# The dt projection of a hybrid decoder layer, computed token-major instead of feature-major

## The edit

`dt` is computed with the roles swapped: 128 tokens of `xnT` are what TensorE holds, and the 16 columns of `wdt` stream past them, 8 such matmuls for each of 16 chunks of tokens and 8 for the decode tokens. The result has tokens on the partitions. The bias is now a broadcast 128x16 tile and is added by VectorE; softplus works on 128x256 and on 16x16. The transposes, the barrier and the separate memory scope are gone, and the buffers of the xBC loop have memory of their own.

```diff
@@ -222,7 +222,7 @@
         c_d = sb("c_d", [128, 1024], F32)
         c_alog = sb("c_alog", [128, 16], F32)
         c_a = sb("c_a", [128, 16], F32)
-        c_dtb = sb("c_dtb", [16, 1], F32)
+        c_dtb = sb("c_dtb", [128, 16], F32)
         c_cwx = sb("c_cwx", [128, 12, 4], F32)
         c_cbx = sb("c_cbx", [128, 12], F32)
         c_cws = sb("c_cws", [128, 8, 3], F32)
@@ -251,7 +251,7 @@
         ycat_ssd = sb("ycat_ssd", [128, 8, TT], BF16, S1)
         us_tok = sb("us_tok", [NS, 1024], BF16, S1)
         xs_T = sb("xs_T", [128, 12, NS], F32, S1)
-        dts_T = sb("dts_T", [16, NS], F32, S1)
+        dt_s = sb("dt_s", [NS, 16], F32, S1)
         S2 = es.enter_context(ExitStack())
         xnT = S2.enter_context(nc.sbuf_tensor("xnT", [128, 8, TT], BF16, side="right"))
         xnT_b = [Buf(xnT) for _ in range(5)]
@@ -382,44 +382,52 @@
             load_wtile = make_wring(ph, "a")
             stx_b = [sb("p2st%d" % j, [3, 128], F32, ph) for j in range(2)]
             stx_d = [P.dsem() for _ in range(2)]
-            phdt = ph.enter_context(ExitStack())
-            dtT = sb("dtT", [16, TT], F32, phdt)
-
-            wdt = sb("wdt", [128, 8, 16], BF16, phdt)
+            wdt = sb("wdt", [128, 8, 16], BF16, ph)
             d_wdt = P.dsem()
             P.dma("pool", [(wdt.t[:], w_dt)], d_wdt, W=[wdt])
-
-            def dt_consume(nb, pb, c0, n):
-                P.op("act", lambda e: e.activation(out=dtT.t[:, c0:c0 + n], in_=pb.t[0:16, 0:n], func=AF.Identity,
-                                                   bias=c_dtb.t[:, 0:1], scale=1.0), R=[pb, c_dtb], W=[dtT])
-            fm_matmul(wdt, xnT, xnT_b, banks, bstate, dt_consume, mcols=16)
-            sp_a = sb("sp_a", [16, TT], F32, phdt)
-            P.op("act", lambda e: e.activation(out=sp_a.t[:], in_=dtT.t[:], func=AF.Abs), R=[dtT], W=[sp_a])
-            P.op("act", lambda e: e.activation(out=sp_a.t[:], in_=sp_a.t[:], func=AF.Exp, scale=-1.0),
-                 R=[sp_a], W=[sp_a])
-            P.op("act", lambda e: e.activation(out=sp_a.t[:], in_=sp_a.t[:], func=AF.Ln, bias=1.0, scale=1.0),
-                 R=[sp_a], W=[sp_a])
-            P.op("dve", lambda e: e.scalar_tensor_tensor(out=dtT.t[:], in0=dtT.t[:], scalar=0.0, in1=sp_a.t[:],
-                                                         op0=ALU.max, op1=ALU.add), R=[dtT, sp_a], W=[dtT])
-            P.op("dve", lambda e: e.tensor_copy(dts_T.t[:], dtT.t[:, T:TT]), R=[dtT], W=[dts_T])
             pdt = banks[bstate["n"] % 6]
             bstate["n"] += 1
-
-            def trdt(e):
+            pds = banks[bstate["n"] % 6]
+            bstate["n"] += 1
+
+            def mmdt(e):
                 last = None
                 for c in range(NCH):
-                    last = e.transpose(pdt.t[:, c * 16:(c + 1) * 16], dtT.t[0:16, c * 128:(c + 1) * 128],
-                                       ident_f.t[0:16, 0:16])
+                    for k in range(8):
+                        last = e.matmul(pdt.t[:, c * 16:(c + 1) * 16], lhsT=xnT[:, k, c * 128:(c + 1) * 128],
+                                        rhs=wdt.t[:, k, :], start=(k == 0), stop=(k == 7))
                 return last
-            P.op("pe", trdt, R=[dtT, ident_f], W=[pdt])
-            P.op("act", lambda e: e.activation(out=dt_tok.t[:].rearrange("p c h -> p (c h)"), in_=pdt.t[:, 0:256],
-                                               func=AF.Copy), R=[pdt], W=[dt_tok])
+            P.op("pe", mmdt, R=[wdt] + xnT_b[0:4], W=[pdt])
+
+            def mmds(e):
+                last = None
+                for k in range(8):
+                    last = e.matmul(pds.t[0:NS, 0:16], lhsT=xnT[:, k, T:TT], rhs=wdt.t[:, k, :],
+                                    start=(k == 0), stop=(k == 7))
+                return last
+            P.op("pe", mmds, R=[wdt, xnT_b[4]], W=[pds])
+            sp_a = sb("sp_a", [128, NCH * 16], F32, ph)
+            sp_s = sb("sp_s", [NS, 16], F32, ph)
+            dtf = dt_tok.t[:].rearrange("p c h -> p (c h)")
+            P.op("dve", lambda e: e.tensor_tensor(out=dt_tok.t[:], in0=pdt.t[:, 0:256].rearrange("p (c h) -> p c h", c=NCH),
+                                                  in1=c_dtb.t[:].unsqueeze(1).to_broadcast([128, NCH, 16]), op=ALU.add),
+                 R=[pdt, c_dtb], W=[dt_tok])
+            P.op("dve", lambda e: e.tensor_tensor(out=dt_s.t[:], in0=pds.t[0:NS, 0:16], in1=c_dtb.t[0:NS, :], op=ALU.add),
+                 R=[pds, c_dtb], W=[dt_s])
+            for (tt, spb) in ((dt_tok, sp_a), (dt_s, sp_s)):
+                tv = dtf if tt is dt_tok else dt_s.t[:]
+                P.op("act", lambda e, tv=tv, spb=spb: e.activation(out=spb.t[:], in_=tv, func=AF.Abs), R=[tt], W=[spb])
+                P.op("act", lambda e, spb=spb: e.activation(out=spb.t[:], in_=spb.t[:], func=AF.Exp, scale=-1.0),
+                     R=[spb], W=[spb])
+                P.op("act", lambda e, spb=spb: e.activation(out=spb.t[:], in_=spb.t[:], func=AF.Ln, bias=1.0, scale=1.0),
+                     R=[spb], W=[spb])
+                P.op("dve", lambda e, tv=tv, spb=spb: e.scalar_tensor_tensor(out=tv, in0=tv, scalar=0.0, in1=spb.t[:],
+                                                                             op0=ALU.max, op1=ALU.add),
+                     R=[tt, spb], W=[tt])
             P.op("dve", lambda e: e.tensor_tensor(out=da_tok.t[:], in0=dt_tok.t[:],
                                                   in1=c_a.t[:].unsqueeze(1).to_broadcast([128, NCH, 16]),
                                                   op=ALU.mult), R=[dt_tok, c_a], W=[da_tok])
 
-            P.barrier()
-            phdt.close()
             raw_b = [sb("p2raw%d" % j, [128, 3 + T], F32, ph) for j in range(2)]
             acc_b = [sb("p2acc%d" % j, [128, T], F32, ph) for j in range(2)]
             sil_b = [Buf(acc_b[j].t) for j in range(2)]
@@ -786,7 +794,6 @@
 
             xs_tok = sb("xs_tok", [NS, 1024], F32, ph)
             BC_s = sb("BC_s", [NS, 512], F32, ph)
-            dt_s = sb("dt_s", [NS, 16], F32, ph)
             dec_s = sb("dec_s", [NS, 16], F32, ph)
             dtx_s = sb("dtx_s", [NS, 1024], F32, ph)
             for half in range(2):
@@ -810,11 +817,6 @@
                 return last
             P.op("pe", trbc, R=[xs_T, ident_f], W=[pb])
             P.op("act", lambda e, pb=pb: e.activation(out=BC_s.t[:], in_=pb.t[0:NS, :], func=AF.Copy), R=[pb], W=[BC_s])
-            pb = nbank()
-            P.op("pe", lambda e, pb=pb: e.transpose(pb.t[0:NS, 0:16], dts_T.t[0:16, :], ident_f.t[0:16, 0:16]),
-                 R=[dts_T, ident_f], W=[pb])
-            P.op("act", lambda e, pb=pb: e.activation(out=dt_s.t[:], in_=pb.t[0:NS, 0:16], func=AF.Copy),
-                 R=[pb], W=[dt_s])
             P.op("dve", lambda e: e.tensor_tensor(out=dec_s.t[:], in0=dt_s.t[:], in1=c_a.t[0:NS, :], op=ALU.mult),
                  R=[dt_s, c_a], W=[dec_s])
             P.op("act", lambda e: e.activation(out=dec_s.t[:], in_=dec_s.t[:], func=AF.Exp), R=[dec_s], W=[dec_s])
```

More of the change, by code:

```diff
@@ L160, in build @@
     alog_bc = din("alog_bc", [128, 16])
-    dtb = din("dtb", [16, 1])
+    dtb = din("dtb", [128, 16])
     cw_xbc = din("cw_xbc", [128, 12, 4])
@@ L1254, in _prep_shared @@
     sh["alog_bc"] = bc(inp["ssd_a_log"][0])
-    sh["dtb"] = np.ascontiguousarray(np.asarray(inp["ssd_dt_bias"][0], f).reshape(16, 1))
+    sh["dtb"] = bc(inp["ssd_dt_bias"][0])
     def fmaj(v, nt):
```

## The program it belongs to

```python
proj = u @ w_in
z, xbc, dt_raw, g_b, g_c, h = jnp.split(proj, SPLITS, axis=-1)
xbc, new_ssd_conv = causal_dwconv(xbc, st_ssd_conv, ssd_conv_w, ssd_conv_b)
xbc = jax.nn.silu(xbc).astype(jnp.float32)
...
dt = jax.nn.softplus(dt_raw.astype(jnp.float32) + ssd_dt_bias.astype(jnp.float32))
a = -jnp.exp(ssd_a_log.astype(jnp.float32))
...
xd = (x * dt[..., None]).reshape(bsz, nc, q, g, r, p)
da = (dt * a).reshape(bsz, nc, q, g, r)
```

## The kernel as it stood

| what | value |
|---|---|
| time, median of 3 runs | 1554.86 us (1551.66 to 1660.66) |
| the profiled execution | 1549.84 us, span 1548.4 us on core 2 |
| spans of the 8 cores | 1538.7 to 1548.4 us, mean granted TensorE clock 0.861 to 0.867 |
| PE busy | 1096.4 us (71%) |
| DVE busy | 768.5 us (50%) |
| ACT busy | 505.1 us (33%) |
| POOL busy | 215.7 us (14%) |

### One profiled run, no edit

How to read it: one execution, slowest core, us unless ns; L and a number is a source line. 1 busy time by engine, 2 the same in 40 slices (tenths; PEclk the granted TensorE clock), 3 DMA queues, 4 the chain that set the end, 5 groups by cost and what they waited for, 6 DMA issues and landing times.

```text
span 1548.4 us, 17645 instructions; the slowest of 8 cores (1538.7 to 1548.4 us)
## 1 busy us (share of the span) xinstructions
PE 1096.4 (71%) x5835; PEld 517.9 (33%) x5945; DVE 768.5 (50%) x915; ACT 505.1 (33%) x692; POOL 215.7 (14%) x296
## 2 busy tenths in 40 slices
PE   1457772555555457989912799699999999169996
PEld 1223331222222223434401344344444444024442
DVE  3506666566666661688882133244554556112222
ACT  2335553444444442211200123254444444000111
POOL 2200000233333331000000000100000000000000
PEclk9979996666666768999966899899999999579998
DMA  7323100000000003354424533322222221643322
GB/s 198 107 48 68 22 1 3 1 1 0 1 0 1 1 1 65 70 148 109 129 99 78 149 136 146 90 35 36 41 35 42 35 37 20 113 96 109 109 96 85
DMA packets 34889, 98.99 MB, mean 64 GB/s; under 512 B 5200, under 2 KB 7232, under 8 KB 33616
## 3 DMA queue, kind: packets, MB, share of 16 engines
q0 software_dynamic: 13680, 33.07, 13.1%
q1 hardware_dynamic: 21120, 64.79, 12.4%
HBM read 104.43 MB, written 26.92 MB: 85 GB/s over the span
## 4 chain that ended last, share of the span: by engine, by line
PE 43%; DVE 22%; DMA 14%; issue 8%; ACT 7%; POOL 4%; SPq 1%; DVEq 0%; ACTq 0%; POOLq 0%
PE p5b L362 20%; PE p4b L1050 8%; DVE p2acc L451 5%; PE p3b L362 5%; DMA p6x<-x_d 4%; PE SEGa L646 3%; DVE Rhi L594 3%; DMA wd<-w_down_t 2%; DMA hq<-st_ssm 2%; DMA arena2b<-w_out_t 2%; DMA p1x<-xp 2%; PE p2b L362 2%; DVE p6y L1215 1%; POOL hT L699 1%; DVE p6o L280 1%
## 5 line engine op out<-in xcount | busy, mean ns | idle before, releaser
L362 PE MATMUL p5b<-xn2T,wrc 128*128 128x512 bf16 (+1 forms) x1724 | 315.1, 338 | 9.2 <-DMA wrc<-w_ffn_t 7.3
L362 PEld LDWEIGHTS p5b<-xn2T,wrc 128*128 128x128 bf16 x1760 | 149.4, 98 | 175.5 <-issue 10.6
L1211 PE MATMUL p6b<-wd,hff 128*128 128x512 bf16 (+1 forms) x734 | 163.1, 383 | 50.0 <-DMA wd<-w_down_t 49.2
L362 PE MATMUL p3b<-xnT,wrb 128*128 128x512 bf16 (+1 forms) x940 | 176.6, 343 | 16.5 <-DVE arena2b L934 10.4
L1115 DVE SCALAR_TENSOR_TENSOR p5acc<-p5raw,c_cwf,p5acc 128x2048 f32<-128x2048 f32 x44 | 103.5, 2351 | 156.0 <-ACT p5acc L1111 153.0
L362 PE MATMUL p2b<-xnT,wra 128*128 128x512 bf16 (+1 forms) x468 | 95.0, 361 | 35.9 <-ACT p2raw L438 28.0
L1211 PEld LDWEIGHTS p6b<-wd,hff 128*128 128x128 bf16 (+1 forms) x748 | 73.2, 98 | 139.6 <-issue 52.7
L362 PEld LDWEIGHTS p3b<-xnT,wrb 128*128 128x128 bf16 x960 | 81.9, 99 | 111.3 <-issue 24.9
L451 DVE SCALAR_TENSOR_TENSOR p2acc<-p2raw,c_cwx,p2acc 128x2048 f32<-128x2048 f32 x36 | 84.6, 2351 | 66.8 <-ACT p2acc L447 64.3
L603 PE MATMUL SEGa<-Rhi,lst_b 128*128 128x512 bf16 x31 | 15.8, 610 | 106.8 <-DVE Rhi L594 104.1
L1102 ACT ACTIVATE p5raw<-p5b 128x512 f32<-128x512 f32 x88 | 52.6, 597 | 118.7 <-PE p5b L362 110.4
(11 more groups left out here) (204 smaller groups left out, 1434.3 us busy)
## 6 DMA issues: line engine op xcount, KB each, us to landing
wrc<-w_ffn_t POOLq DMA_DIRECT2D x44, 256.0 KB, 3.5
p1x<-xp SPq DMA_DIRECT2D x16, 512.0 KB, 4.4
hq<-st_ssm SPq DMA_DIRECT2D x16, 512.0 KB, 4.4
ssm_s<-ob SPq DMA_DIRECT2D x16, 512.0 KB, 2.9
p4x<-xp SPq DMA_DIRECT2D x16, 512.0 KB, 3.9
x_d<-p4y SPq DMA_DIRECT2D x16, 512.0 KB, 2.8
p6x<-x_d SPq DMA_DIRECT2D x16, 512.0 KB, 3.9
y_p<-p6o SPq DMA_DIRECT2D x16, 512.0 KB, 2.9
```

Source lines behind the costliest of these rows:

```text
L362: last = e.matmul(pb.t[0:mcols, 0:n], lhsT=wt.t[:, k, 0:mcols], rhs=xT[:, k, c0:c0 + n], start=(k == 0), stop=(k == 7))
L1211: last = e.matmul(pb.t[0:n, :], lhsT=hff.t[:, k, c0:c0 + n], rhs=wd_v[:, k, hf * 512:(hf + 1) * 512], start=(k == 0), stop=(k == NFT - 1))
```

## A guess before measuring

The prediction took the serial dt prelude before the first xBC matmul as the bound; 15.6 us there and 0.2 us in decode were summed to about 16 us, from 1554.86 to 1538 us, range 1530 to 1546.

## Measured

Run time went down by 1.4%.

The kernel after the change takes 1529.58 us (median of 8 runs, 1527.74 to 1534.09), the kernel before 1551.08 us (median of 10). The ratio is 0.9864, 95% interval 0.985 to 0.9878: 21.1 us less. Ratios leave out the executions in which a die showed a lower clock, so in this document they count and not a median of few runs; a difference given in us is one minus the ratio, times 1551.08, unless it says otherwise.

The account below looks back on a forecast made before the run.

Parts of the forecast that it names:

- The bottleneck and the path: dt prelude before xBC: nothing overlaps, wholly on the ending chain; an unchanged loop of about 12.2 us a tile passes the shift on.
- the price of the added work: dt projection: 136 added pairs of full-width load and 16-column matmul, 66 to 126 ns each, 9 to 17 us, likeliest 13.
- Two smaller terms: Before and at xBC's start: wdt's transfer as before; first two tiles slow for some 4 us, or up to 2 back.
- The prediction's own terms, 15.6 and 0.2 us: TensorE reaches xBC at 84.5 instead of 100.1 us, 15.6 us less; one transpose less in the decode part, 0.2 us.
- The way in which it might have ended slower: Conv loop and scan: short loads leave TensorE's clock low, 17 us more, net about 1 us slower, 1556; over 2% slower: 0.02.

## Afterwards

### Why the prediction was wrong in size

The main cause of the outcome is that TensorE no longer waits. Before, it did its 10 us of dt matmuls and then stood until the softplus was done, 9.6 us, and again, behind the barrier, 7.3 us until the first xBC weights had landed; the loop behind it passed the whole delay on. In the old layout, removing the barrier alone gave 5.6 us, and moving the transposes behind the third tile of xBC gave another 12.5 us. The new layout gave the last 2.9 us, a difference whose 95% intervals overlap. These shares belong to this order of steps: with the new layout in place, putting the barrier back cost 10.5 us.

| kernel | against before, slowest core | mean of the 8 cores' spans |
|---|---|---|
| before | | 1542.8 us (11 executions) |
| old layout, barrier gone | 5.6 us less | 1536.7 us (4) |
| the same, transposes behind the third xBC tile | 18.1 us less | 1523.1 us (3) |
| the change | 21.1 us less | 1520.8 us (9) |
| the change with the barrier put back | 10.5 us less | 1529.0 us (2) |
| the change with its 128 pairs issued four times | 6.4 us less | 1535.2 us (8) |

The mean over the cores differs by at most 3.5 us between executions of one kernel, and it gives the same order and much the same steps. The change was measured in another series than the five others, and the kernel before was 1.9 us slower there, so the last step between old and new layout is known as 2 to 4 us and no better.

**The bottleneck and the path were right.** The prediction read the prelude as a serial stretch wholly on the ending chain and said that the gain would be handed on through an unchanged loop. On the mean of 8 cores, xBC began 22.7 us earlier, counted from the issue of the dt weights (`wdt`), and the last store 23.6 us earlier. The loop over the xBC tiles stayed at 12.2 us a tile.

**The step that failed is the price of the added work.** The prediction gave a pair of a full weight load and a 16-column matmul 66 to 126 ns, taken from transposes, and so 136 pairs likeliest 13 us. They took 3.8 us, 27.8 ns a pair, and in a kernel that issued the 128 full pairs four times over, all 512 ran at the same pace. The mistake lies in the rows that were taken as a likeness, and in how they were read. A transpose streams 128 columns, which is 53 ns at 2.4 GHz and 107 ns at 1.2 GHz, and in the two groups behind the 66 and the 126 ns the transposes start 56 and 107 ns apart: the stream alone sets their pace, and the load of 128 columns beside it adds next to nothing. What was above that in 66 and 126 is the length of the last record, 216 and 263 ns, spread over a group of 16 and of 8. So the rows said nothing of what a pair costs when the stream is short. With 16 columns the stream is 13 ns at 1.2 GHz, and a pair took 27.8. Scale the part that moves with the columns, and bound the rest.

The record of one instruction is no price either. The groups of the kernel after between 71 and 77 us (busy us, mean ns of one, idle before) have 104 ns for a load and 174 ns for a matmul:

```profile
L397 PE MATMUL p2b<-wdt,xnT 128*128 128x16 bf16 x128 | 3.6, 174 | 5.6 <-DMA wdt<-w_dt 5.6
L397 PEld LDWEIGHTS p2b<-wdt,xnT 128*128 128x128 bf16 x128 | 3.5, 104 | 5.7 <-issue 5.7
```

128 of them still fit in 3.6 us, since they overlap; busy time over count, 28 ns, is what a pair costs in a stream.

The Trainium skill, page "TensorE: Matmul & The Clock Gate", section "Wait — 56ns, not 53.3ns?", says that the distance between two starts stays above about 25 ns however few columns a matmul has; the 27.8 ns here agree. The same page of the Trainium skill, section "LDWEIGHTS (loading the stationary operand)", gives the time of a load in ns as its columns divided by 1.2. That is 107 ns for 128 columns and agrees with the record of 104 ns, but as a price for each load in a row it would make 14.5 us of the 136 (an estimate from that page), and the measured 3.8 us decide against that use.

**Two smaller terms.** The prediction let wdt's transfer land as before, 2.4 us behind its issue. With four weight transfers queued right behind it, it took 3.0 us on the mean of 8 cores: 4.0 to 4.2 us on three of them, the slowest among these, and 2.3 to 2.4 on the others. With the barrier put back, so that nothing is queued behind it, it took 2.3 to 2.5 us on all eight. The first xBC matmuls did start slow, 0.43 us apart, as allowed for, but on the mean for 3.1 us instead of 4.5 before, which is an estimated 0.7 us (half of the difference).

**The sum.** On the slowest core, xBC was to start 15.6 us after wdt's issue and started 8.0 us after it: 9.3 us less for the pairs and 1.8 us more for the transfer. The end was forecast from 1554.86 us, a median of three; ten runs give 1551.08, and that is 3.8 us of the miss. The prediction's own terms, 15.6 and 0.2 us, come to 1539.1 us and not to 1538. The end moved by 21.5 us between the medians, 5.7 more than these terms, and not by the 7.6 that xBC's start suggests.

The cores lie further apart now. Their spans in the profiled executions were 1538.7 to 1548.4 us before and 1510.3 to 1528.0 us after, so the mean core gained 3 us more than the slowest, which sets the time; over all executions the distance is 8 to 14 us before and 10 to 23 after. Most of it opens in the short-convolution phase: the scan ended between 566.4 and 571.7 us on the eight cores of the kernel after, and that phase between 804.0 and 817.2 (before, 589.6 to 596.0 and 829.9 to 834.9). The two cores that took least for the phase, 237.4 and 239.5 us, had the highest granted clock in it, 0.892 and 0.893, and the other six, with 239.9 to 246.9 us, had 0.881 to 0.888. Why they differ was not tested.

**The way in which it might have ended slower did not happen.** It had TensorE's clock stay low through the scan because of the many short loads. From its own start to its own end, the scan had a granted clock of 0.68 on the slowest core before and after, and 0.69 on the mean of the eight.

### What to carry to other kernels

The barrier between the small prelude and the loop stood there only because memory was reused, and it held back the loop's first weight transfers until the prelude's last operation: 5.6 us in the old layout, 10.5 in the new one. Smaller or borrowed buffers remove the reason for such a barrier. When it goes, look at once at what stands ahead of the loop in the program of the engine that feeds it; here that order was worth twice the barrier (12.5 against 5.6 us), and a layout that makes the transposes needless settles the order by itself. Price short matmuls by busy time over count in a stream of the same number of columns, and if there is none, give the sum both bounds. Compare the clock of a stage over the stage itself, before and after, and not over the same microseconds: a window that stays put while the stage moves takes in a piece of the next one.

### What the runs showed of the hardware

- A stream of pairs of a 128x128 bf16 load and a 16-column matmul runs at 27.8 ns a pair, in 128 as in 512 of them, although each load is recorded with 104 ns and each matmul with 174 ns. All of these pairs ran ahead of the rise of TensorE's rate; what a pair costs at the high rate, no run shows.
- Behind such a stream the matmuls still ran at the low rate (512 columns in 0.43 us, 1.2 GHz): in the kernel after for the first 1.6 to 4.7 us of xBC on the eight cores, and behind 512 pairs for 1.7 to 5.1 us. Behind the 40 matmuls of mostly 512 columns of the old layout, with nothing between, they started at 0.22 us on all eight. The first record of the clock in these traces comes only where the spacing shortens, and until then the granted clock reads 1.00; so this early in a trace the spacing, and not that column, tells the rate. In the kernel before, where TensorE had waited for the softplus, the column reads 0.50 from 84 to 104 us.
- TensorE can run out of instructions. In the kernel with four times the pairs it stood 1.9 to 4.9 us on the eight cores, each time behind the first 195 pairs, and on six of them 0.2 to 0.4 us more, 128 or 256 pairs later. The DMA engines carry a queue named "instruction", with packets of 16 KB. In all 14 stops TensorE went on 1.4 to 1.5 us after such a packet had ended. On core 7 that packet ran from 80.65 to 82.09 us, and the matmuls went on at 83.47. The queues of that core from 72.0 to 80.6 us, from 80.6 to 82.2 and from 82.2 to 83.4 (queue: packets, MB, share of 16 engines):

```profile
q0 software_dynamic: 633, 0.94, 93.9%
...
q0 software_dynamic: 75, 0.12, 43.7%
q8 instruction: 1, 0.02, 5.6%
...
q0 software_dynamic: 8, 0.01, 7.9%
```

- The packet came late because of the weight transfers that the same engines carry. With the change's own 136 pairs it started 2.1 to 2.2 us behind the first pair on all eight cores when the barrier held the weight transfers back, and 4.7 to 6.7 us behind it when they were issued at once. The change has 136 pairs, fewer than the 195 behind which the first stop came. The four weight transfers of the kernel with more pairs landed after 8.9 us (median, against 3.8 us for such transfers in its FFN). That kernel was not run with its transfers held back, so that the same delay makes its stops is read from its packets alone. Windows of core 7 (PE busy in the second column, DMA share second to last) show the same:

```profile
73.10:78.60 5.50, 5.35 (x195) 5.31 (x196) 0.00 (x0) 0.00 (x0) 0.60 (x2) 1.00 0.98 112
78.60:83.40 4.80, 0.00 (x0) 0.00 (x0) 0.00 (x0) 0.00 (x0) 0.00 (x0) 1.00 0.65 90
83.40:87.10 3.70, 3.56 (x128) 3.49 (x128) 0.00 (x0) 0.00 (x0) 0.00 (x0) 1.00 0.02 6
```
